# Prompt attention: one signal for each half's scaling of probabilities, and transposes that wait half by half

### Which function is being tuned?

```python
s = jnp.einsum("btgjd,bsgd->bgjts", qg, k).astype(jnp.float32) * (NSA_DH ** -0.5)
valid = (dist >= 0) & (dist < WINDOW) & (k_pos[None, :] >= 0)
p = jax.nn.softmax(jnp.where(valid, s, NEG_INF), axis=-1)
o = jnp.einsum("bgjts,bsgd->btgjd", p.astype(v.dtype), v)
...
o = g[:, :, 0, :, None] * o_cmp + g[:, :, 1, :, None] * o_slc + g[:, :, 2, :, None] * o_win
```

### Which lines change?

The list of counters gets one more name, `pa`. The scaling of half 0 now increments `pa` and that of half 1 increments `p`; before, only the second of the two carried an increment. TensorE waits for `pa` ahead of the transposes of half 0, and for `p` between the two halves. ScalarE's copy still waits for all transposes of the unit (`t`). No arithmetic changes.

```diff
-        UN = Units("s t o e ta dm mx rc fa p")
+        UN = Units("s t o e ta dm mx rc fa pa p")
...
             def t(R, u):
                 qt, br = QT[u], u % 2
-                UN.done(pe, "p", R, u)
+                UN.done(pe, "pa", R, u)
                 UN.done(pe, "ta", R, u - 1)
                 for g2 in range(2):
+                    if g2:
+                        UN.done(pe, "p", R, u)
                     for kt in range(qt + 1):
                         mm = pe.transpose(ps[:, 5 + g2, kt * 128:(kt + 1) * 128],
                                           prob[:, br, 512 * g2 + kt * 128:512 * g2 + (kt + 1) * 128], K["ident"])
...
                 for k in range(2):
                     pr = prob[:, br, 512 * k:512 * k + n]
                     op = ve.tensor_scalar(pr, pr, fac[:, br, k:k + 1], None, ALU.mult)
-                op.then_inc(UN.sem["p"], 1)
+                    op.then_inc(UN.sem[("pa", "p")[k]], 1)
```

### What does the profiler show before the change?

The page is one execution under the profiler, slowest core; times in us unless marked ns, Lnnn a source line. Parts: engine busy times, 40 slices in busy tenths (PEclk is TensorE's granted clock), DMA queues, the critical chain, the costliest instruction groups (busy, mean ns, idle before and its releaser), DMA issues.

```text
span 1840.0 us, 35455 instructions
## 1 busy us (share of the span) xinstructions
PE 1725.0 (94%) x13422; PEld 1573.3 (86%) x13422; DVE 999.3 (54%) x1536; ACT 694.7 (38%) x1271; POOL 403.6 (22%) x644
## 2 busy tenths in 40 slices
PE   8999998999999999999888898888979999999997
PEld 8999887999999998999555567666668999999997
DVE  3356578545544446224788754635547645444545
ACT  3223224333333223232677755544543433333223
POOL 0005326000000224000200065554617200000113
PEclk9999889999999999998999999999999999999998
DMA  6221131322222322323200088988842222223232
GB/s 252 92 69 58 35 110 47 108 83 88 91 82 89 92 85 73 124 68 104 75 1 1 1 260 267 304 263 278 275 158 70 83 82 91 90 81 93 84 93 72
DMA packets 90930, 205.70 MB, mean 112 GB/s; under 512 B 13353, under 2 KB 52810, under 8 KB 90194
## 3 DMA queue, kind: packets, MB, share of 16 engines
q1 hardware_dynamic: 73026, 145.00, 24.8%
q0 software_dynamic: 16800, 54.76, 8.9%
q10 hardware_dynamic: 1008, 4.60, 0.6%
HBM read 187.54 MB, written 16.76 MB: 111 GB/s over the span
## 4 chain that ended last, share of the span: by engine, by line
PE 78%; DVE 10%; SPq 4%; DMA 3%; issue 3%; ACT 2%; ACTq 0%; DVEq 0%; POOL 0%; POOLq 0%
PE ps L1418 55%; PE ps L1433 6%; SPq L531 4%; PE ps L767 2%; PE ps L768 2%; PE ps L696 2%; PE ps L710 2%; DVE rest L1131 1%; DMA slots<-in_slc_k 1%; DVE piece_parts L1948 1%; DVE slots L2173 1%; DMA slots<-in_slc_v 1%; PE ps L865 1%; PE ps L770 1%; PE ps L771 1%
## 5 line engine op out<-in xcount | busy, mean ns | idle before, releaser
L1418 PE MATMUL ps<-x_parts,piece_parts 128*128 128x272 f32 x5952 | 758.2, 290 | 9.8 <-DVE x_parts L1962 7.8
L1418 PEld LDWEIGHTS ps<-x_parts,piece_parts 128*128 128x128 f32 x5952 | 753.1, 190 | 12.8 <-DVE piece_parts L1948 7.7
L1948 DVE TENSOR_TENSOR piece_parts<-ring,piece_parts 128x1024 fp32r<-128x1024 f32 (+1 forms) x200 | 255.7, 1283 | 245.4 <-ACT piece_parts L1716 241.0
L1716 ACT ACTIVATE piece_parts<-ring 128x1024 fp32r<-128x1024 f32 (+1 forms) x200 | 205.8, 1032 | 154.7 <-DMA ring<-in_w_down 100.5
L1418 PE MATMUL ps<-big_parts,piece_parts 128*128 128x272 f32 x1568 | 250.7, 292 | 6.4 <-DVE big_parts L1281 6.4
L1418 PEld LDWEIGHTS ps<-big_parts,piece_parts 128*128 128x128 f32 x1568 | 219.3, 192 | 8.4 <-issue 8.1
L984 ACT ACTIVATE chunk_hi<-slots 128x512 fp32r<-128x512 f32 x128 | 78.9, 628 | 128.7 <-PE ps L770 128.7
L1418 PE MATMUL ps<-hidden_parts,piece_parts 128*128 128x272 f32 x592 | 122.2, 288 | 0.0
L1170 DVE TENSOR_TENSOR slots_low<-slots,chunk_hi 128x512 fp32r<-128x512 f32 x128 | 86.2, 690 | 64.3 <-ACT chunk_hi L984 63.9
L767 PE MATMUL ps<-chunk_hi,x_parts 128*128 128x512 f32 x256 | 103.2, 403 | 9.7 <-DVE ring L1244 5.0
L2423 POOL COPY slots<-slots 128x2 f32 (+1 forms) x44 | 9.0, 206 | 449.1 <-ACT slots L1907 449.1
(11 more groups left out here) (322 smaller groups left out, 2280.9 us busy)
## 6 DMA issues: line engine op xcount, KB each, us to landing
ring<-in_w_up SPq DMA_DIRECT2D x88, 512.0 KB, 3.4
ring<-in_w_in SPq DMA_DIRECT2D x48, 512.0 KB, 3.5
ring<-in_w_down SPq DMA_DIRECT2D x32, 512.0 KB, 3.5
slots<-in_cmp_k SPq DMA_DIRECT2D x128, 128.0 KB, 3.3
slots<-in_cmp_v POOLq DMA_DIRECT2D x128, 128.0 KB, 2.7
slots<-in_slc_k SPq DMA_DIRECT2D x128, 128.0 KB, 5.7
slots<-in_slc_v POOLq DMA_DIRECT2D x96, 128.0 KB, 2.7
ring<-in_w_out SPq DMA_DIRECT2D x16, 512.0 KB, 3.5
```

The costliest lines, as they stand in the source:

```text
L1418: mm = pe.matmul(ps[:, 2 * psum_set + h, 0:HT], split[slot][w_part][:, k * 128:(k + 1) * 128], rhs(k)[v_part][:, TOK[h]], start=start and ...
L1716: act.activation(split[s][0][:, 0:size], raw[s][:, 0:size], ACT.Copy).then_inc(w_hi, 1)
L1948: ve.tensor_tensor(split[s][1][:, 0:size], raw[s][:, 0:size], as_f32(split[s][0][:, 0:size]), ALU.subtract).then_inc(w_lo, 1)
```

### What were the times without the change?

| | |
|---|---|
| median time | 1839.25 us |
| profiled execution, time | 1841.6 us |
| profiled execution, span | 1840.0 us |
| PE (TensorE matmul) busy | 1725.0 us, 94% |
| PEld (its weight load) busy | 1573.3 us, 86% |
| DVE (VectorE) busy | 999.3 us, 54% |
| ACT (ScalarE) busy | 694.7 us, 38% |
| transposes L696 | 320, from 882.6 to 1052.7 us of the span |
| scalings L1146 | 128, from 881.7 to 1051.1 us of the span |

### What was expected?

No engine full: rounds alternate between VectorE and the VectorE-TensorE-ScalarE hand-over around the seam. 7 us of early start less 2 to 4 us of waits was put at 3 to 6 us net, about 4.5: 1835 us, range 1829.5 to 1840.5.

### Faster or slower?

The kernel needs nearly the same time, 0.35% less.

The changed kernel takes 1834.03 us (median of 12 runs, 1831.22 to 1838.31), the kernel before 1840.11 us in the runs taken beside it (12 runs, 1835.46 to 1846.27). The ratio is 0.9965, with a 95% interval from 0.9953 to 0.9977: 6.1 us less.

The account below looks back on a forecast made before the run.

Parts of the forecast that it names:

- these two hand-overs: Per round, VectorE's scaling to TensorE's transposes at the last and second units; starting earlier brings at best 0.87 us.
- 7 us of early start: Transposes starting a scaling earlier at the eighth and second units: 0.87 us per round at best, over eight rounds.
- the seam: At the last unit, transposes end some 0.4 us earlier; VectorE waits only 0.38 us for exponentials, so 0.38 arrives.
- The cost of the second wait: TensorE's extra wait inside each unit's transposes: up to 0.17 us at three units, 0.25 to 0.5 us per round.
- The second signal: VectorE's additional signal after a scaling: same work, no visible cost.
- The strongest case against it: Wait costs 0.17 us in all eight units, second half delayed, early start swallowed: 11 us less the 7, hence 1843 us.

### Why was the prediction right, and where its terms were off?

**The main cause.** The kernel got 6.1 us faster (ratio 0.9965) because, at the two places of every attention round (eight units) where the chain of waits goes from VectorE's scaling to TensorE's transposes, the transposes start once the first of two scalings is done. In the trace they begin 0.33 us sooner at the round's last unit (0.80 to 0.47 us after the start of the scaling) and 0.40 us sooner at its second unit (0.94 to 0.54 us). That is 0.73 us, and the middle round read there fell from 21.73 to 21.00 us. The six middle rounds together gave 4.3 us, the last one 0.6 us. With the early start at all units but the second and the eighth, a round still took 21.72 us and the kernel 1839.9 us against 1839.7 us before the change, ratio 1.0001; with it at the second, seventh and eighth only, a round took 21.03 us and the ratio was 0.9978. So it is not that TensorE idles less in general: with the six other units early, its waits for scalings in the six middle rounds fell from 35.1 to 31.5 us, and the rounds took 130.10 against 130.14 us.

**The place and the range were right.** The prediction forecast 1835 us, between 1829.5 and 1840.5, a change within 0.5% as the likeliest, and a net gain of 3 to 6 us from just these two hand-overs. Measured were 1834.0 us and 6.1 us, just above it. The sum itself was added up wrong: 7 us of early start less 2 to 4 us of cost are 3 to 5 us, not 3 to 6. And two of its terms were mis-sized, with errors that partly cancel: the early start came out 0.14 us a round smaller, about 1.1 us in eight, and the cost of 2 to 4 us was not there. That 1835 us lies so near is in part luck.

**The early start was taken too large.** The prediction put 0.38 and up to 0.49 us on the two hand-overs, 0.87 us a round. The second of these was the duration of the second scaling. But the two scalings overlap at their ends: a pair of 0.88 us is made of two that take 0.49 us each by the chain, so they start 0.4 us apart, and only that distance can be won. Measured were 0.40 us there. At the seam, where one round passes into the next, the sum went by the 0.38 us that VectorE waited for the exponentials; what arrived was the 0.33 us by which the transposes moved, and 0.15 us of that wait is left.

**The cost of the second wait was not there.** The step was that TensorE's additional wait costs up to 0.17 us at three units of a round, 2 to 4 us in all, after an issue gap of 0.17 us in the weight loader's rows. With both signals and both waits in place but no early start, the kernel took 1840.4 us against 1839.7 us (ratio 1.0005, interval 0.9992 to 1.0019), a round 21.72 us against 21.73 us, and four transposes still led to the next group in 0.59 us. That gap is idle time of the weight loader beside a busy matmul stream, and a wait whose count has been reached while the transposes ahead of it still run did not lengthen the stream here. The Trainium skill, "TensorE: Matmul & The Clock Gate", section "Step-by-step: what each phase is for", says that the sequencer goes on to the next instruction as soon as it has handed one over and does not wait for it to drain; the run is in line with it, with 0.00 us added to the group of four.

**The second signal was rightly taken as free.** The pair of scalings lasts 0.75 us (384 keys) and 0.88 us (512 keys) with one signal and with two. The Trainium skill, "VectorE: DVE Perf Modes", section "The DRAIN you can't avoid", reports the same total time for a row of VectorE operations whether each of them signals or only the last; the trace agrees.

**A link of the chain was missed.** The prediction let the seam hang on the last unit alone. With the early start only at the second and the eighth unit the round took 21.19 us, so 0.19 us of the 0.73 were missing: TensorE was still at the scores of the next round, which it makes behind the transposes of the seventh unit, and the eighth unit's transposes began 0.64 us after the start of their scaling instead of 0.47. With the seventh unit added they began after 0.48 us, and the round took 21.03 us.

**The strongest case against it did not occur.** It had the wait cost 0.17 us in all 64 units while other waits swallow the early start. Neither was so: the wait alone left the round at 21.72 us, and 0.73 us per round came through.

**What stays open: the first round.** From its first scaling to its drain it shrank from 23.34 to 21.27 us in the profiled runs, 2.07 us. Two parts of this are early starts: 0.39 us at its first unit (transposes 0.97 and now 0.58 us behind the scaling's start) and 0.33 us at the seam. The other 1.35 us go to TensorE's clock: it stood at 0.50 of full speed, so at 1.2 GHz, for about 6.8 us around the first transposes of the stage before and for about 3.4 us after. In the first round the second unit's transposes and the products behind them, before:

```profile
885.83 1.94 PE L696 MATMUL ps<-rest,slots 128*128 128x128 f32 x8
887.70 1.57 PE L710 MATMUL ps<-slots,ring 128*64 128x128 f32 x16
```

and after:

```profile
883.16 1.07 PE L698 MATMUL ps<-rest,slots 128*128 128x128 f32 x8
884.15 1.09 PE L712 MATMUL ps<-slots,ring 128*64 128x128 f32 x16
```

They are 0.87 and 0.48 us shorter, 1.35 us together. The clock fell while TensorE stood nearly idle, with 1.97 us of idle time, 0.70 us of scores and another 1.89 us in the trace before (1.50 us for the last in the one after), and rose while transposes and products ran on. A second trace of the changed kernel had 3.4 us too, and so had the one with six early units, the first among them. Five traces had 6.8 us: that of the kernel before, three variants with a late first unit (its transposes wait for both scalings), and the one with the early start at the first unit alone, where the clock fell a microsecond before the first scaling. Of the five traces in which it fell 0.2 to 0.5 us behind the first scaling, the three with an early first unit had 3.4 us and the two with a late one 6.8 us; of the three in which it fell 0.9 to 1.0 us ahead, all had 6.8 us. That speaks for both being needed, the early first unit and the moment of the fall, but eight traces don't settle it. The Trainium skill, "TensorE: Matmul & The Clock Gate", section "What's actually happening", says that how many matmuls run slow before the clock rises differs from run to run of one kernel; the traces agree in so far as 3.4 and 6.8 us both occurred with an early first unit. The clock's share is not needed for the result: without it the profiled stage gives 4.3 + 0.6 + 0.7 = 5.6 us, inside the measured interval (0.9953 to 0.9977 of 1840.11 us are 4.2 to 8.6 us less). A single pair of traces could not have shown a gain of this size: up to the first scaling of the stage the eight traces took 876.2 to 881.7 us, and behind its last drain 784.3 to 789.9 us, although no variant changes anything there.

### What carries over to other kernels?

When one engine makes two results in a row and another uses them in the same order, signal each by itself: the consumer starts earlier by the distance between the starts of the two producers, 0.33 to 0.40 us here, and not by the full duration that the rows show for one. Count it only where the chain passes from the one to the other (two of eight units in a middle round here), and look one step further back in the consumer's own queue, since what stands ahead of the early work must be done by then; here that took a third unit. The extra wait inside the stream of transposes was free here, where its count arrived while the stream ran.

### What did the runs show of the hardware that was not expected?

- An idle gap that the weight loader shows as "issue" (0.17 us before each group) was no price of a wait: a further wait in the middle of a group left its length at 0.59 us for four transposes and 1.09 us for eight.
- TensorE's clock falls to half once around the stage's first transposes, for about 3.4 us in three of eight traces and about 6.8 us in five, and nothing between; from the traces before and after the change this makes 1.35 us in the first round. It also fell once more in the last round in four of the eight traces, where TensorE is idle for part of the time: with the second wait alone that round took 21.28 us (1029.06 to 1050.34) instead of 20.04 us, with a granted clock of 0.50 in the window from 1047 to 1049 us. In the other four, both traces of the changed kernel among them, it stood at 1.00 until the drain. One or two traces of a kernel don't show how often this happens.
